# A fused transformer block: modulation in quarters, q, k, v in contraction order, and one fixed order of loads

## What was changed

- The host hands over w_ada, w_in and w_out laid out in the pieces that the loads take, so that each of the 128 partitions reads one unbroken run of 16 KB (12 KB for q, k, v), where it read runs of 4 KB or 2 KB. The two router matrices come as one.
- sc1 and sh1 are made in four quarters of 512 columns: sc1 on TensorE, sh1 as products on VectorE. Each quarter is turned into columns, with the contraction index on the partitions, by small matmuls.
- x is normalized and transposed first, without scale and shift; ScalarE then applies both to four blocks of 128 of the transposed input in each quarter.
- q, k and v are accumulated over the contraction in six banks of PSUM at once: each quarter brings the rows of w_qkv for its four blocks. From chunk 3 on the projections are as before.
- All halves 4 to 11 are products on VectorE; half 9 was on TensorE.
- SyncE issues x and every weight of the mixer. In each quarter: sh1, sc1, then w_qkv. After that: two pieces of w_ada, then one piece of w_in or w_out, always in this order, and the bias and gain rows of a half behind its pieces. GpSimd issues no loads.
- On ScalarE's queue the SiLU of c comes after seven small loads, ahead of the router's weights, where it came after all of them.

```diff
-            for n in range(HALVES):
+            for t in range(TT):
+                sp.dma_start(xv[:, t, :], x_d[:, t, :]).then_inc(x_in[t], 16)
+            for q in range(QUARTERS):
+                for piece, s in enumerate((2, 3, 0, 1)):
+                    if q:
+                        sp.wait_ge(slot_free[s], q)
+                    sp.dma_start(ring[:, s, :], w_ada[4 * q + piece]).then_inc(landed[s], 16)
+                for half in range(2):
+                    if q:
+                        sp.wait_ge(slot_free[4 + half], q)
+                    sp.dma_start(ring[:, 4 + half, 0:3072], w_qkv[2 * q + half]).then_inc(landed[4 + half], 16)
+            def load_chunk(m, half):
+                if half == 0:
+                    sp.wait_ge(slot_free[4], QUARTERS + m - EARLY_CHUNKS)
+                else:
+                    sp.wait_ge(w_done, TT * m)
+                src = w_gmlp[2 * (m - EARLY_CHUNKS) + half] if m < WIN else w_out[2 * (m - WIN) + half]
+                sp.dma_start(ring[:, 4 + half, :], src).then_inc(landed[4 + half], 16)
+
+            for n in range(FIRST, HALVES):
                 col = D * MOD_COLUMN[n // 2] + HALF * (n % 2)
                 for s in range(4):
-                    if n:
-                        sp.wait_ge(slot_free[s], n)
-                    ahead = 4 * n + s - 4 * 5
-                    if ahead >= 0:
-
-                        piece = min(2 + ahead * 4 // 7, 18)
-                        sp.wait_ge(chunk_in[piece % 2], 16 * (piece // 2 + 1))
-                    sp.dma_start(ada_slot(s), ada_d[:, 4 * s:4 * s + 4, col:col + HALF]).then_inc(landed[s], 16)
-                if n == 0:
+                    sp.wait_ge(slot_free[s], n)
+                    sp.dma_start(ring[:, s, :], w_ada[4 * n + s]).then_inc(landed[s], 16)
+                    if s % 2:
+                        load_chunk(EARLY_CHUNKS + n - FIRST, s // 2)
+                if n == FIRST:
                     sp.wait_ge(constants, 1)
                 else:
-                    sp.wait_ge(rows_ready, n)
+                    sp.wait_ge(rows_ready, n - FIRST)
                 sp.dma_start(bias_rows[0:1, :], b_ada[0:1, col:col + HALF]).then_inc(bias_in, 16)
                 if n // 2 in gain_of:
                     g = gain_of[n // 2][0:1, HALF * (n % 2):HALF * (n % 2 + 1)]
-                    to = gain_rows[0:97:32, :] if n in PE_HALVES else gain_rows[:]
-                    sp.dma_start(to, g.broadcast_to([to.shape[0], HALF])).then_inc(gainrow_in, 16)
+                    sp.dma_start(gain_rows[:], g.broadcast_to([P, HALF])).then_inc(gainrow_in, 16)
+            sp.wait_ge(t_done, T_AT["yT", 7] + 1)
...
+            def sc1_copy(q):
+                act.wait_ge(slot_free[1], q + 1)
+                if q:
+                    act.wait_ge(cols1_done, 2 * q)
+                nc.scalar.copy(sc1_rows, sc1_ps).then_inc(sc1_ready, 1)
+
+            def modulate(q):
+                act.wait_ge(cols1_ready, q + 1)
+                if q == 0:
+                    act.wait_ge(xT0_out, 8)
+                for k in range(4 * q, 4 * q + 4):
+                    nc.scalar.activation(T[:, k, :], T[:, k, :], ACT.Identity, bias=sh1c[:, k:k + 1],
+                                         scale=G1c[:, k:k + 1]).then_inc(aT_ready, 1)
+
+            for q in range(QUARTERS):
+                sc1_copy(q)
+                modulate(q)
+                if q == 0:
+                    act.dma_start(gain_v, gmlp_g.rearrange("a h d -> a (h d)").broadcast_to([P, HEADS * HD])).then_inc(gain_in, 16)
+                    act.wait_ge(trig_in, 1)
+                    nc.scalar.activation(angle[:], angle[:], ACT.Sin).then_inc(trig, 1)
 
...
+            def sh1_products(q, s):
+
+                dve.wait_ge(landed[s], 16 * (q + 1))
+                if q and s == 2:
+                    dve.wait_ge(cols1_done, 2 * q)
+                for j in range(8):
+                    k = 8 * (s - 2) + j
+                    w = quarter_slot(s)[:, j, :]
+                    if k == 0:
+                        ins = V.tensor_scalar(sh1_sum, w, vec_cols[:, 0:1], None, ALU.mult)
+                    else:
+                        ins = V.scalar_tensor_tensor(sh1_sum, w, vec_cols[:, k:k + 1], sh1_sum, ALU.mult, ALU.add)
+                    if j < 7:
+                        ch.link(ins)
+                ins.then_inc(slot_free[s], 1)
+                dve.wait_ge(slot_free[s], q + 1)
+
+            def cols1(q):
+
+                own = slice(4 * q, 4 * q + 4)
+                dve.wait_ge(cols1_done, 2 * q + 2)
+                V.tensor_tensor(sh1c[:, own], cols_ps[:, 8 * q + 4:8 * q + 8], b_sh1[:, own], ALU.add)
+                ch.link(V.scalar_tensor_tensor(G1c[:, own], cols_ps[:, 8 * q:8 * q + 4], 1.0, b_sc1[:, own], ALU.add, ALU.add))
+                V.tensor_tensor(G1c[:, own], G1c[:, own], g_pre[:, own], ALU.mult).then_inc(cols1_ready, 1)
+
+            sh1_products(0, 2)
+            dve.wait_ge(x_square, TT)
+            ch.link(rsqrt_mean(stats[:, 2:4], stats[:, 0:2], D))
+            V.tensor_scalar(newton[:, 0:2], stats[:, 2:4], 1.0, None, ALU.mult).then_inc(rs_ready, 1)
+            V.tensor_scalar(av[:, 0, :], xv[:, 0, :], stats[:, 2:3], None, ALU.mult).then_inc(normed[0], 1)
+            sh1_products(0, 3)
+            cols1(0)
...
             products(4, range(4))
-            products(5, range(4))
-            products(6, range(2))
...
-            rows(9)
-            products(10, range(4))
+            products(8, range(2, 4))
+            products(9, range(4))
 
             def mix_gain(m, t):
 
-                dve.wait_ge(wide_out, 6)
+                dve.wait_ge(wide_out, 2)
                 dve.wait_ge(z_out, 2 * (WIN + m) + t + 1)
                 part = av[:, t, CH * m:CH * m + CH]
                 ch.link(V.tensor_tensor(part, part, Gt[:, 0, CH * m:CH * m + CH], ALU.mult))
 
             for t in range(TT):
                 mix_gain(0, t)
+            products(10, range(4))
+            for t in range(TT):
+                mix_gain(1, t)
             products(11, range(4))
             for t in range(TT):
-                mix_gain(1, t)
-            for t in range(TT):
...
+            def sc1(q, s):
+
+                pe.wait_ge(landed[s], 16 * (q + 1))
+                if s == 0:
+                    if q:
+                        pe.wait_ge(sc1_ready, q)
+                    else:
+                        pe.wait_ge(c_ready, 1)
+                for j in range(8):
+                    k = 8 * s + j
+                    g = 32 * (k % 4)
+                    ins = M.matmul(sc1_ps[g:g + 32, :], c_wide[:, k, :], quarter_slot(s)[:, j, :], start=(k < 4), stop=(k >= KC - 4))
+                ins.then_inc(slot_free[s], 1)
+
+            def columns(q):
+
+                pe.wait_ge(sc1_ready, q + 1)
+                for j in range(4):
+                    ins = M.matmul(cols_ps[:, 8 * q + j:8 * q + j + 1], sc1_rows[:, P * j:P * j + P], sel[:], start=True, stop=True)
+                ins.then_inc(cols1_done, 1)
+                pe.wait_ge(slot_free[3], q + 1)
+                for j in range(4, 8):
+                    ins = M.matmul(cols_ps[:, 8 * q + j:8 * q + j + 1], sh1_sum[:, P * (j - 4):P * (j - 4) + P], ones[:, 0:1], start=True, stop=True)
+                ins.then_inc(cols1_done, 1)
+
+            def early(q):
+
+                for half in range(2):
+                    s = 4 + half
+                    pe.wait_ge(landed[s], 16 * (q + 1))
+                    for j in range(2):
+                        k = 4 * q + 2 * half + j
+                        pe.wait_ge(aT_ready, k + 1)
+                        last = k == KC - 1
+                        for m, t in [(m, t) for m in (2, 0, 1) for t in range(TT)] if last else [(m, t) for t in range(TT) for m in range(EARLY_CHUNKS)]:
+                            ins = M.matmul(ps[:, 2 * m + t, :], T[:, k, P * t:P * t + P], early_slot(s)[:, j, CH * m:CH * m + CH],
+                                           start=(k == 0), stop=last)
+                            if last:
+                                ins.then_inc(w_done, 1)
+                    if not last:
+                        ins.then_inc(slot_free[s], 1)
+
+            sc1(0, 0)
+            sc1(0, 1)
+            columns(0)
+            pe.wait_ge(xT0_out, 10)
+            for q in range(QUARTERS):
+                early(q)
+                if q < QUARTERS - 1:
+                    sc1(q + 1, 0)
+                    sc1(q + 1, 1)
+                    columns(q + 1)
...
-            def project(m):
+            def project(m, midway=None):
 
                 for half in range(2):
-                    pe.wait_ge(chunk_in[half], 16 * (m + 1))
+                    if half and midway is not None:
+                        widen(midway)
+                    pe.wait_ge(landed[4 + half], 16 * (QUARTERS + m + 1 - EARLY_CHUNKS))
                     for t in range(TT):
-                        if half == 0 and m:
```

(106 more changed lines are left out.)

196 lines of the change are left out of this document (84 added, 112 removed).

## What the kernel has to compute

```python
mod = silu(c) @ w_ada + b_ada                    # 2048 -> 6 * 2048
sh1, sc1, gt1, sh2, sc2, gt2 = split(mod)
a = rms_norm(x, g_mix_pre) * (1 + sc1) + sh1
z = a @ w_in                                     # 2048 -> 3584: q 1024, k 256, v 256, u 1024, gate 1024
y = concat(rms_norm(window_attention(rope(q), rope(k), v, sink)),
           rms_norm(spatial_gating(gelu(u), gelu(gate)))) * g_group
h = x + gt1 * rms_norm(y @ w_out, g_mix_post)
f = rms_norm(h, g_ffn_pre) * (1 + sc2) + sh2
y = hier_moe(f)                                  # router, then 16 experts: 2048 -> 1024 (gate, up) -> 2048
out = h + gt2 * rms_norm(y, g_ffn_post)
```

## Baseline

| | |
|---|---|
| time, median of 3 runs | 1495.25 us (1494.96 to 1496.57) |
| the profiled execution: its time | 1496.67 us |
| its span in the trace | 1494.8 us |
| TensorE busy | 1259.1 us, 84% of the span |
| VectorE busy | 358.9 us, 24% |
| ScalarE busy | 158.9 us, 11% |
| read from device memory | 558.12 MB, 375 GB/s over the span |
| chain of waits, share of the span | TensorE 49%, DMA 43%, VectorE 3% |

### Its profile

The page is one execution under the profiler, slowest core; times in us unless marked ns, Lnnn a source line. Parts: engine busy times, 40 slices in busy tenths (PEclk is TensorE's granted clock), DMA queues, the critical chain, the costliest instruction groups (busy, mean ns, idle before and its releaser), DMA issues.

```text
span 1494.8 us, 12270 instructions
## 1 busy us (share of the span) xinstructions
PE 1259.1 (84%) x5025; PEld 507.7 (34%) x5025; DVE 358.9 (24%) x660; ACT 158.9 (11%) x264; POOL 31.8 (2%) x69
## 2 busy tenths in 40 slices
PE   0648999999799899979899778799977899977974
PEld 0104445544444453313343222253322243322221
DVE  0216564676861430002001002001000100100104
ACT  1001011220111211000110000020000011000001
POOL 1000000000001000000000000000000000000001
PEclk9878999999899989999999999999999999999997
DMA  8997999875784959999999999999999999999992
GB/s 301 380 403 279 347 372 402 330 294 203 295 337 172 391 197 393 429 428 429 427 427 427 429 427 427 428 427 416 428 427 427 428 427 430 428 427 427 429 427 91
DMA packets 73086, 561.07 MB, mean 375 GB/s; under 512 B 9604, under 2 KB 10668, under 8 KB 47944
## 3 DMA queue, kind: packets, MB, share of 16 engines
q1 hardware_dynamic: 54472, 508.66, 81.7%
q0 software_dynamic: 11888, 48.24, 8.6%
q10 hardware_dynamic: 6672, 3.38, 0.8%
HBM read 558.12 MB, written 2.10 MB: 375 GB/s over the span
## 4 chain that ended last, share of the span: by engine, by line
PE 49%; DMA 43%; DVE 3%; ACTq 2%; ACT 1%; issue 1%; DVEq 0%
DMA ring<-in_w_up 35%; PE ps L1153 18%; PE ps L1354 14%; PE ps L1379 6%; PE ps L1315 4%; DMA ring<-in_w_ada 4%; DMA ring<-in_w_in 2%; PE ps L1122 2%; DMA ring<-in_w_down 2%; PE ps L1328 1%; ACTq L379 1%; PE ps L1135 1%; PE ps L1141 1%; ACTq L380 1%; PE ps L1212 1%
## 5 line engine op out<-in xcount | busy, mean ns | idle before, releaser
L1354 PE MATMUL ps<-ring,X 128*64 128x512 f32 x2048 | 462.6, 600 | 97.7 <-DMA ring<-in_w_up 50.7
L1153 PE MATMUL ps<-ring,T 128*128 128x512 f32 x704 | 304.5, 594 | 2.6 <-DVE Z L770 1.3
L1354 PEld LDWEIGHTS ps<-ring,X 128*64 128x64 f32 x2048 | 140.5, 137 | 415.9 <-issue 249.4
L1379 PE MATMUL ps<-ring,bias_rows 128*64 128x512 f32 x1024 | 228.9, 599 | 13.8 <-DMA ring<-in_w_down 10.0
L1041 DVE TENSOR_TENSOR mod_rows<-mod_rows,ps 128x512 f32<-128x512 f32 x16 | 11.0, 688 | 811.1 <-ACT mod_rows L537 811.1
L1153 PEld LDWEIGHTS ps<-ring,T 128*128 128x128 f32 x704 | 133.7, 191 | 170.8 <-issue 166.1
L1379 PEld LDWEIGHTS ps<-ring,bias_rows 128*64 128x64 f32 x1024 | 70.8, 137 | 159.3 <-issue 134.1
L706 DVE SCALAR_TENSOR_TENSOR ring<-ring,vec_cols 128x1024 f32<-128x1024 f32 x77 | 98.9, 1285 | 2.8
L1122 PE MATMUL ps<-ring,c_wide 128*32 128x512 f32 x320 | 48.5, 749 | 36.4 <-DMA ring<-in_w_ada 30.0
L1315 PE MATMUL ps<-gain_rows,Z 128*128 128x256 f32 x256 | 68.3, 420 | 1.6 <-DVE gain_rows L1009 1.6
L1315 PEld LDWEIGHTS ps<-gain_rows,Z 128*128 128x128 f32 x256 | 62.3, 328 | 12.4 <-issue 9.7
(11 more groups left out here) (214 smaller groups left out, 474.7 us busy)
## 6 DMA issues: line engine op xcount, KB each, us to landing
ring<-in_w_gate SPq DMA_DIRECT2D x64, 2048.0 KB, 23.0
ring<-in_w_up SPq DMA_DIRECT2D x64, 2048.0 KB, 24.6
ring<-in_w_down SPq DMA_DIRECT2D x64, 2048.0 KB, 25.6
ring<-in_w_ada SPq DMA_DIRECT2D x48, 2048.0 KB, 16.8
ring<-in_w_in POOLq DMA_DIRECT2D x14, 2048.0 KB, 14.9
ring<-in_w_out POOLq DMA_DIRECT2D x8, 2048.0 KB, 8.8
X<-in_x ACTq DMA_DIRECT2D x1, 2048.0 KB, 12.6
Z<-in_x POOLq DMA_DIRECT2D x1, 2048.0 KB, 14.1
```

Of the source, the lines that this page charges most:

```text
L1153: ins = M.matmul(ps[:, W0B + t, :], T[:, kk, P * t:P * t + P], chunk_slot(4 + half)[:, k, :], start=(kk == 0), stop=(kk == KC - 1))
L1354: ins = M.matmul(ps[64 * h:64 * h + 64, q % 2, :], xT[:, k, BLK * m:BLK * m + BLK], ada_slot(s)[:, j, CH * h:CH * h + CH], start=(k == 0), ...
L1379: ins = M.matmul(ps[64 * r:64 * r + 64, 5 + cc, :], w, down_slot(s)[:, j, 1024 * h + CH * cc:1024 * h + CH * cc + CH], start=(k == 0), sto ...
```

## Measured

The kernel needs nearly the same time, 0.47% more.

The changed kernel takes 1502.45 us (median of 6 runs, 1500.36 to 1506.54) against 1495.87 us (1494.96 to 1496.57): it is slower, ratio 1.0047, 95% interval 1.0034 to 1.0061.

A forecast was written before the change was run, and what follows sets the result against it. The prediction took TensorE to bound the mixer and the weight stream the expert stage, so mixer gains would move the end. It summed 72 + 4 - 26 - 3 = 47 us faster, to 1448 us, range 1430 to 1466.

The forecast's parts named there:

- Its frame: Whole kernel: the mixer is bounded by TensorE, and ending it earlier moves the whole end by as much, the expert stage being unchanged.
- the two stalls at the output projections: Output projections, halves 10 and 11: late pieces, bias and gain rows stall TensorE twice, 13 us each, 26 in all.
- the first stage's gain: Start of the mixer up to the fourth projection: it starts at 147 us instead of 218.67, a gain of 72 us.
- VectorE's extra work: VectorE in the mixer: two halves more, 16 products of 1285 ns each, 20.6 us a half, mostly in its gaps.
- the loads pace the quarters at 28.6 us: First stage: each quarter brings 11.5 MB, 28.6 us at 403 GB/s, and TensorE needs less time in it.
- its 3 us: Mixer outside the two stalls: a tighter stream of loads costs 3 us.
- The 4 us expected from taking half 9 off TensorE: TensorE in the mixer: the modulation half taken off it gives some 4 us more.
- The way to the other side: First stage: q, k, v passes all at the lower clock double their 83 us, leaving 10 of 72; slower overall had chance 0.04.
- Its 1520 us: Whole kernel: time forecast if q, k, v passes all ran at the lower clock and stalls were twice as long.

## Afterwards

### Why the prediction was wrong

The prediction was 1448 us, 47 us faster; measured were 1502.45 us, slower by 6.6. Its frame held: the mixer ends when TensorE is through, and the expert stage moves with it one to one. Of its sum the two stalls at the output projections came out at about their size; the first stage's gain was put too high, and VectorE's extra work at nothing.

**The main cause of the measured outcome.** The early start of q, k and v did win 50.2 us on TensorE, and the mixer gave all of it back, the largest part, 35.7 us, at the output projections. There the one fixed order of loads holds back the modulation halves 10 and 11. SyncE issues the last two pieces of w_ada of each of them only behind a chunk half of w_out whose buffer a projection must first free, and their gain row only when the next projection has ended; TensorE asks for the half 13 to 15 us after those pieces are issued. It stood 13.56 and 12.13 us for them and ran the matmuls behind at the lower clock; the lead fell from 27.8 us at the first output chunk to -7.9 at the fourth. With only the issue order of the last three halves changed, so that pieces and gain rows come ahead of the held chunk halves, the kernel took 1482.15 us, 20.3 less and 0.85% faster than the kernel before. With the order kept and 12 of the 32 products of the two halves left out on VectorE, those ahead of the late pieces, it took 1502.72 us, no less.

**The stalls: right in size, in part by luck.** The prediction counted two stalls of 13 us, from the 15.6 us that three pieces take to load; the idle times were 13.56 and 12.13. But the loads of the last two pieces lay under a projection: VectorE began on the third piece 0.4 us after TensorE ran out of work in one half, and 1 us before in the other. The stall was what comes behind it: 13 us of VectorE's work, eight products, the bias and the gain, and beside it the gain row, which landed 11.2 and 9.7 us after its own late issue, 0.4 us before it was used.

Their effect was larger than the 26 us of the sum. They are 25.7 us of the 35.7 us lost between the first and the fourth output chunk. The rest it did not count: four spreads stand between these chunks, of 1.7, 1.7, 3.6 and 3.6 us, where two of 1.7 stood, 7.2 us more; and passes after an idle time ran partly at the lower clock (32 passes in 16.20 us instead of 13.9, 64 in 28.42 instead of 27.63), 3.1 us.

**The first stage: 72 us forecast, 50.2 measured. This step failed.** It was said that the loads pace the quarters at 28.6 us, TensorE needing less, and that the first scale is there soon after 31 us. The first q, k, v pass began at 54.90 us; by the forecast it should have been 35 (the fourth quarter's at 121, less three quarters of 28.6). Three things stood ahead that the sum did not have. ScalarE issued small loads, four of them of 4.45 to 5.95 us each, before it normalized the second half of x at 29.69 us, though its input was ready at 22; TensorE then stood 7.44 us for w_spatial, whose transposes come before the first scale; and the scale, its row, the columns and the shift followed one after the other. With w_spatial's transposes put after them the first pass began at 47.41 us and the kernel took 1497.82 us, 4.6 less; what the small loads and the chain cost is read from the trace, no run takes them away. From there TensorE set the pace: 54.90 to 84.97 is 30.1 us a quarter, 22.5 for the passes where 20.8 were reckoned, and 7.6 for the scale, the columns and the waits between, which nothing overlaps.

**VectorE's extra work "mostly in its gaps": this step failed too.** The sum has no term for it; its 3 us are for a tighter stream of loads. The work itself was put too low as well. It was taken as two halves more, 41 us; it is three, sh1's two and half 9, and the products took 67 us more: 20 for half 9, and 47 for sh1, in 64 products of half the width and 0.75 us where the full ones take 1.285. At the first attention three pieces of half 5 stood in VectorE's program ahead of the copy of q, and VectorE began on the third at 203.19 us: TensorE stood 10.56 us, and the scores behind it took 7.5 instead of 5.3. With two pieces ahead instead of three the kernel took 1491.8 us, 10.7 less. At the spatial gate two pieces of half 8 stood between the two normalizations: TensorE stood 16.29 us, and with six of those eight products left out 8.37, the kernel at 1493.74 us, 8.7 less. The 4 us expected from taking half 9 off TensorE did not come either. By the traces its 7 us of matmuls had filled time in which VectorE prepared the gate; without them TensorE stands that time, and the lead shrank from 35.2 to 27.8 us. No run puts half 9 back alone.

The sum by the trace: 50.2 for the first stage, less 12.7 at the attention, 2.3 up to the seventh chunk, 7.4 at the gate, 35.7 at the output projections and 2.0 after them, is -9.9 us, the difference of the two spans. Against the 47 us forecast that is 57 us less: 22 from the first stage, 11 from the gate (7.4 lost, 4 expected), 10 from the output projections (35.7 lost, 26 allowed) and 14 from the rest (17 lost, 3 allowed).

**The way to the other side** that the prediction named, all q, k, v passes at the lower clock, did not come: they took 22.5 us a quarter, near the 20.8 of full speed. Its 1520 us does not follow from its own terms, which give about 1536 (10 + 4 - 52 - 3, or 41 us slower). The kernel became slower by another way, one that the prediction had seen and priced as a deduction only.

### What to carry to other kernels

When one engine issues all loads in one fixed order, each load that waits for a buffer holds every load behind it. Go through the order and ask of each wait who needs the loads behind it and when; put the pieces whose buffers are free ahead of the one that must wait. Do the same for the small rows at the end of the order: here a gain row was as late as the pieces.

A wait that the profile puts down to a vector engine can be that engine's own wait for a load. Look at its timeline just before, and test it by taking work off it: if the end does not move, that part of its work is not the cause. Then look at what stands behind the late load, for it is on the path once the load is late.

An engine that "has gaps" is free only at the places of its program where the work stands. Price the work where it is put, against the next result that somebody needs, and not by its busy share.

### What the runs showed of the hardware

In the changed kernel a small load waited long beside the stream of weights. w_spatial (512 KB in runs of 512 bytes, issued at 3.92 us on ScalarE's queue) landed after 40.4 us while SyncE's stream of 16 KB runs went past it, and it did so again in the kernel with its transposes put later. In the kernel before it took 27.7 us beside runs of 4 KB, and had all of x ahead of it on its queue. The Trainium skill, "DMA: Bandwidth & Descriptors", section "Queues, rings and completion order", states that each DMA engine takes turns between its queues packet by packet; the two landing times do not contradict that, but no run here shows the turns, or changed the size of the runs alone.

Issuing small loads can also hold an engine, as ScalarE's timeline in the changed kernel shows (issues are marked ACTq; these loads come behind the SiLU of c, which has six small loads ahead of it):

```profile
9.01 5.67 ACTq L392 DMA_DIRECT2D sink_b<-in_sink_logits  x1
...
23.69 5.95 ACTq L395 DMA_DIRECT2D w_router<-in_w_router  x1
29.69 2.00 ACT L397 ACTIVATE A<-X,stats 128x2048 f32<-128x2048 f32 x1 [19.11 <-issue]
```

Four loads of 2 to 160 KB took ScalarE 20.6 us to issue, and its next computation, whose input was ready at 22 us, began at 29.69; a 2 MB load took SyncE 0.33 us to issue.

Behind its idle times of 13.56 and 12.13 us TensorE ran at the lower of its two clocks at first: four passes that take 1.88 us took 3.78, 1.2 GHz instead of 2.4, and the mean granted clock over 420 to 460 us was 0.83. With the late pieces loaded first TensorE's idle times were 3.15 and 3.08 us; the 32 passes behind each took 14.00 and 15.70 us, against 13.90 at full clock, and the mean granted clock over the same stretch was 0.96. The Trainium skill, "TensorE: Matmul & The Clock Gate", section "What's actually happening", states that the throttled state is the default and activity releases it. The traces agree in this, that the slow passes stand behind idle time.
